# Transposed input loaded by pieces, rotary angles on GpSimd, and three products of zeros in the first unit

### What does this kernel compute?

```python
def rmsnorm(x, g):
    y = xf * lax.rsqrt(jnp.mean(xf * xf, axis=-1, keepdims=True) + EPS)
    return y * g
h = rmsnorm(x, g_mix_pre)
proj = h @ w_in                      # 1024 -> 2048
q, k = apply_partial_rope(...)       # angles = positions * inv_freq, then cos and sin
v = proj[..., 1024:1536]; u = proj[..., 1536:]
mem_n = rmsnorm(mem, g_mem)          # needed by the cross attention of this block
```

### Which lines change?

The host also hands over x transposed (xT), laid out as the kernel wants it. Its four pieces of 256 KB are loaded in turn with the four pieces of the first unit of weights, into the room of y; ScalarE and VectorE split them from there. The transposes of x on TensorE are gone. x itself is loaded later, before the fourth unit of weights, and its squares are summed behind the splits of the next units; so the roots 1/rms come later, and the second to fourth units write to four different PSUM banks and are all computed before the roots are wanted. The gains are the first load of ScalarE's queue, and the constants come as one load behind the second unit. The angles move from VectorE to GpSimd, as 24 steps of which each waits for the one before (three fused operations of an angle become six). Products of zeros, 128x256, stand at two places inside the first unit and one behind it.

```diff
-            for t in range(NT):
-                sp.dma_start(xn[:, t, :], x_in[t * P:(t + 1) * P, :]).then_inc(sem(f"x_in{t}"), 16)
             for i in range(4):
+                sp.dma_start(xraw[:, 2 * i:2 * i + 2, :], xT_in[:, 2 * i:2 * i + 2, :]).then_inc(sem(f"xT_in{i}"), 16)
                 sp.dma_start(raw[:, 0, 512 * i:512 * i + 512], stream[0, :, 512 * i:512 * i + 512])\
                     .then_inc(sem(f"first_in{i}"), 16)
             for j in range(1, RING):
+                if j == 3:
+                    for t in range(NT):
+                        sp.dma_start(xn[:, t, :], x_in[t * P:(t + 1) * P, :]).then_inc(sem("x_in"), 16)
                 sp.dma_start(raw[:, j, :], stream[j, :, :]).then_inc(landed[j], 16)
                 if j == 1:
-                    sp.dma_start(cst[:, CONST_FIRST:], consts_in[:, CONST_FIRST:]).then_inc(sem("cst_in"), 16)
+                    sp.dma_start(cst[:], consts_in).then_inc(sem("cst_in"), 16)
...
         def _(pool):
-            pool.wait_ge(sem("cst_first_in"), 16)
...
+            pool.wait_ge(sem("first_hi"), 1)
+            pool.dma_start(posi[:], pos_in.partition_broadcast(P)).then_inc(sem("pos_in"), 16)
+            pool.dma_start(lam[:], gains_in[:, LAM:]).then_inc(sem("lam_in"), 16)
+            pool.wait_ge(sem("pos_in"), 16)
+            pool.wait_ge(sem("cst_in"), 16)
...
+            def step(ins):
+
+                made[0] += 1
+                ins.then_inc(sem("angles"), 1)
+                pool.wait_ge(sem("angles"), made[0])
+
+            step(nc.gpsimd.tensor_copy(ang, posi[:]))
+            step(nc.gpsimd.tensor_scalar(ang, ang, const("invfreq"), None, ALU.mult))
+
+            def angle(out_, shift, turn):
+
+                step(nc.gpsimd.tensor_scalar(turns, ang, 1.0 / two_pi, turn, ALU.mult, ALU.add))
+                step(nc.gpsimd.tensor_scalar(turns, turns, magic, None, ALU.add))
+                step(nc.gpsimd.tensor_scalar(turns, turns, -magic, None, ALU.add))
+                step(nc.gpsimd.tensor_scalar(part, turns, -c1, None, ALU.mult))
+                step(nc.gpsimd.tensor_tensor(out_[:], part, ang, ALU.add))
...
+                step(nc.gpsimd.tensor_scalar(out_[:], out_[:], shift, 3.1415925, ALU.add, ALU.min))
+                step(nc.gpsimd.tensor_scalar(out_[:], out_[:], -3.1415925, None, ALU.max))
+
+            angle(sinT, 0.0, 0.0)
             power("x0.0")
             power("x0.1")
...
-            pool.wait_ge(sem("norm_sq"), 4)
-            pool.wait_ge(hi_ready, 5)
+            pool.wait_ge(hi_ready, 4)
             pool.dma_start(y[:], mem_in.rearrange("(t p) d -> p t d", p=P)).then_inc(sem("mem_in"), 16)
...
+            pool.wait_ge(unit_done, 2)
             pool.dma_start(gb[:], rows_in[0, :].partition_broadcast(P)).then_inc(sem("gb_in"), 16)
+            angle(cosT, math.pi / 2, 0.25)
...
-            act.dma_start(cst[:, 0:CONST_FIRST], consts_in[:, 0:CONST_FIRST]).then_inc(sem("cst_first_in"), 16)
             act.dma_start(gains[:], gains_in[:, 0:LAM]).then_inc(sem("gains_in"), 16)
-            norm_squares(0, xn, lambda c: chunk(y, c), parts=range(2))
+            act.wait_ge(sem("warm_in"), 1)
+            nc.scalar.activation(small[:, 0:1], gb[:, 0:1], ACT.Copy)
+            x_scratch = kxT[:].rearrange("p (c k) n -> p c (k n)", c=4)
             act.wait_ge(sem("gains_in"), 16)
             for i in range(4):
-                norm_hi(0, xTh, (2 * i, 2 * i + 1))
+                act.wait_ge(sem(f"xT_in{i}"), 16)
+                for kt in (2 * i, 2 * i + 1):
+                    nc.scalar.activation(xTh[:, kt, :], xraw[:, kt, :], ACT.Copy, scale=gain("g_mix_pre", kt))\
+                        .then_inc(sem("norm_hi"), 1)
                 act.wait_ge(sem(f"first_in{i}"), 16)
                 nc.scalar.activation(whi[:, 0, 512 * i:512 * i + 512], raw[:, 0, 512 * i:512 * i + 512],
                                      ACT.Copy).then_inc(sem("first_hi") if i < 3 else hi_ready, 1)
-            for j in range(1, 4):
-                split(j)
+            split(1)
+            split(2)
+            norm_squares(0, xn, lambda c: x_scratch[:, c, :], parts=range(2))
+            split(3)
...
-            act.wait_ge(sem("angles"), 2)
+            act.wait_ge(sem("angles"), ANGLE_STEPS)
             nc.scalar.activation(sinT[:], sinT[:], ACT.Sin).then_inc(sem("trig"), 1)
             nc.scalar.activation(cosT[:], cosT[:], ACT.Sin).then_inc(sem("trig"), 1)
...
             for i in range(4):
-                norm_lo(0, xTh, xTl, (2 * i, 2 * i + 1))
+                dve.wait_ge(sem(f"xT_in{i}"), 16)
+                dve.wait_ge(sem("norm_hi"), 2 * i + 2)
+                for kt in (2 * i, 2 * i + 1):
+                    nc.vector.scalar_tensor_tensor(xTl[:, kt, :], xraw[:, kt, :], gain("g_mix_pre", kt),
+                                                   xTh[:, kt, :], ALU.mult, ALU.subtract)\
+                        .then_inc(sem("xT_ready"), 1)
...
-            angle(sinT, 0.0, 0.0)
             u0 = BASE["in"]
             split(u0 + 1 + RING)
 
-            dve.wait_ge(sem("angles"), 1)
-            angle(cosT, math.pi / 2, 0.25)
...
-            def raw_transposes():
...
+            def zeros():
+
+                nc.tensor.matmul(TB[0][:, 0:256], gb[:, 0:P], gb[:, 0:256], start=True, stop=True)
 
             def first_unit():
...
                 for i in range(5):
+                    if i in (1, 3):
+                        zeros()
                     if i < 4:
...
-            nc.tensor.matmul(TB[0][:, 0:256], gb[:, 0:P], gb[:, 0:256], start=True, stop=True)
-            raw_transposes()
+            zeros()
             u0 = BASE["in"]
             first_unit()
-            second_unit(u0 + 1)
+            zeros()
+            for u in range(u0 + 1, u0 + 4):
+                early_unit(u)
+            pe.wait_ge(sem("cst_in"), 16)
             pe.wait_ge(rstd_ready, pow_at("x0.1") + 1)
             for t in range(NT):
                 ins = nc.tensor.matmul(TB[1][:, P * t:P * t + P], rstd[:, POW_COL[f"x0.{t}"]].broadcast_to([P, P]),
                                        ident, start=True, stop=True)
             ins.then_inc(sem("rstd_wide"), 1)
-            unit(u0 + 2, rows)
-            unit(u0 + 3, rows)
             unit(u0 + 4, columns)
             unit(u0 + 5, columns)
```

More of the change, by code:

```diff
@@ L108 @@
 N_POW = _at
+ANGLE_STEPS = 24
 CONST = {}
@@ L116 @@
     _at += _n
-CONST_FIRST = CONST["zeros"][0]
 N_CONST = _at
@@ L139, in bank_reads, with build @@
     return n
-def build(nc, stream, x_in, mem_in, pos_in, gains_in, rows_in, consts_in, poolm_in, wpool_in, retm_in,
+def build(nc, stream, x_in, xT_in, mem_in, pos_in, gains_in, rows_in, consts_in, poolm_in, wpool_in, retm_in,
           hgm_in, cmpw_in, cmps_in, out):
@@ L163, in build @@
         x2 = sb(ctx, "x2", [P, KT, 2 * S], F32R)
+        xraw = y[:].rearrange("p t n -> p (t n)").rearrange("p (k n) -> p k n", k=KT)
         xTh, xTl = x2[:, :, 0:S], x2[:, :, S:2 * S]
@@ L348, in bank, with first_bank @@
             return (u - base) % 2
+        def first_bank(u):
+            return (G[0], G[1], DB[0], DB[1])[u]
         def pow_at(name):
@@ L441, in load_row @@
                 pool.dma_start(gb[:], rows_in[r, :].partition_broadcast(P)).then_inc(sem("gb_in"), 16)
+            pool.wait_ge(sem("first_hi"), 1)
[3 more added lines that the diff above has]
+            pool.wait_ge(sem("cst_in"), 16)
+            two_pi = 2.0 * math.pi
+            c1, c2 = 201 / 32, 2029 / 2 ** 20
@@ new lines, in _ @@
+            c3 = two_pi - c1 - c2
+            magic = 12582912.0
+            ang, turns, part = qraw[:, 0, 0:S], qraw[:, 1, 0:S], qraw[:, 0, S:2 * S]
+            made = [0]
+            def step(ins):
[10 more added lines that the diff above has]
+                step(nc.gpsimd.tensor_tensor(out_[:], part, ang, ALU.add))
+                step(nc.gpsimd.tensor_scalar(part, turns, -c2, None, ALU.mult))
+                step(nc.gpsimd.tensor_tensor(out_[:], part, out_[:], ALU.add))
+                step(nc.gpsimd.tensor_scalar(part, turns, -c3, None, ALU.mult))
+                step(nc.gpsimd.tensor_tensor(out_[:], part, out_[:], ALU.add))
+                step(nc.gpsimd.tensor_scalar(out_[:], out_[:], shift, 3.1415925, ALU.add, ALU.min))
+                step(nc.gpsimd.tensor_scalar(out_[:], out_[:], -3.1415925, None, ALU.max))
@@ L443, in _ @@
+            angle(sinT, 0.0, 0.0)
             power("x0.0")
             power("x0.1")
-            pool.wait_ge(hi_ready, 2)
-            pool.dma_start(posi[:], pos_in.partition_broadcast(P)).then_inc(sem("pos_in"), 16)
-            pool.dma_start(lam[:], gains_in[:, LAM:]).then_inc(sem("lam_in"), 16)
-            pool.wait_ge(sem("norm_sq"), 4)
-            pool.wait_ge(hi_ready, 5)
+            pool.wait_ge(hi_ready, 4)
             pool.dma_start(y[:], mem_in.rearrange("(t p) d -> p t d", p=P)).then_inc(sem("mem_in"), 16)
-            pool.dma_start(poolm[:], poolm_in).then_inc(sem("poolm_in"), 16)
@@ L454, in _ @@
```

(50 more changed lines are left out.)

### Where does the old version spend its time?

The page is one execution under the profiler, slowest core; times in us unless marked ns, Lnnn a source line. Parts: engine busy times, 40 slices in busy tenths (PEclk is TensorE's granted clock), DMA queues, the critical chain, the costliest instruction groups (busy, mean ns, idle before and its releaser), DMA issues.

```text
span 1019.8 us, 17235 instructions
## 1 busy us (share of the span) xinstructions
PE 1008.9 (99%) x6914; PEld 905.6 (89%) x6914; DVE 761.3 (75%) x1041; ACT 539.2 (53%) x757; POOL 31.8 (3%) x49
## 2 busy tenths in 40 slices
PE   8999999999999999999999999999999999999997
PEld 7999899898888889998888888889999988888885
DVE  6888587698887457897788888447788869888632
ACT  6876485574544346865464544336534365454431
POOL 1100000000000001000000000001000100000000
PEclk9999999999999999999999999999999999999999
DMA  9833554266555546443345555555434237555521
GB/s 342 349 135 134 197 198 152 86 226 209 205 185 188 204 165 269 176 157 126 125 165 206 203 177 197 206 181 208 166 130 166 84 129 248 201 197 178 201 83 42
DMA packets 27293, 183.41 MB, mean 180 GB/s; under 512 B 3200, under 2 KB 3472, under 8 KB 6112
## 3 DMA queue, kind: packets, MB, share of 16 engines
q1 hardware_dynamic: 25056, 175.01, 48.0%
q0 software_dynamic: 1744, 7.16, 1.9%
q10 hardware_dynamic: 432, 0.37, 0.1%
HBM read 181.48 MB, written 1.05 MB: 179 GB/s over the span
## 4 chain that ended last, share of the span: by engine, by line
PE 99%; ACT 1%; DVE 0%; issue 0%; ACTq 0%
PE GT L1918 11%; PE D L1918 11%; PE GT L1881 10%; PE GT L1882 9%; PE GT L1883 9%; PE D L1881 8%; PE D L1883 8%; PE D L1882 8%; PE GT L1924 6%; PE D L1924 5%; PE D L2652 1%; PE GT L2088 1%; PE GT L2146 1%; PE D L2510 1%; PE GT L2525 1%; PE GT L2107 1%
## 5 line engine op out<-in xcount | busy, mean ns | idle before, releaser
L1033 DVE TENSOR_TENSOR s_wlo<-s_raw,s_whi 128x2048 fp32r<-128x2048 f32 (+1 forms) x164 | 355.5, 2170 | 97.4 <-ACT s_whi L516 95.8
L516 ACT ACTIVATE s_whi<-s_raw 128x2048 fp32r<-128x2048 f32 (+1 forms) x164 | 298.0, 1820 | 140.5 <-PE D L1883 86.1
L1918 PE MATMUL GT<-s_x,s_whi 128*128 128x512 f32 x512 | 124.4, 390 | 0.0
L1918 PE MATMUL D<-s_x,s_whi 128*128 128x512 f32 x480 | 116.4, 390 | 0.0
L1918 PEld LDWEIGHTS GT<-s_x,s_whi 128*128 128x128 f32 x512 | 93.6, 188 | 17.3
L1881 PE MATMUL D<-s_whi,s_hTh 128*128 128x512 f32 x264 | 103.0, 390 | 0.0
L1883 PE MATMUL D<-s_whi,s_hTl 128*128 128x512 f32 x264 | 102.7, 389 | 0.0
L1882 PE MATMUL D<-s_wlo,s_hTh 128*128 128x512 f32 x264 | 102.7, 389 | 0.0
L1918 PEld LDWEIGHTS D<-s_x,s_whi 128*128 128x128 f32 x480 | 87.8, 188 | 16.3
L1881 PE MATMUL GT<-s_x,s_whi 128*128 128x256 f32 x336 | 94.6, 282 | 0.0
L1883 PE MATMUL GT<-s_x,s_wlo 128*128 128x256 f32 x336 | 93.4, 278 | 0.0
(11 more groups left out here) (409 smaller groups left out, 1788.6 us busy)
## 6 DMA issues: line engine op xcount, KB each, us to landing
s_raw<-in_stream SPq DMA_DIRECT2D x164, 1024.0 KB, 4.8
s_gb<-in_rows POOLq DMA_DIRECT2D x4, 512.0 KB, 4.1
s_xn<-in_x SPq DMA_DIRECT2D x2, 512.0 KB, 4.6
s_raw<-in_stream SPq DMA_DIRECT2D x4, 256.0 KB, 6.6
s_y<-in_mem POOLq DMA_DIRECT2D x1, 1024.0 KB, 10.2
s_w<-in_cmpw POOLq DMA_DIRECT2D x1, 1024.0 KB, 10.9
s_poolm<-in_poolm POOLq DMA_DIRECT2D x1, 768.0 KB, 12.1
s_retd<-in_retm POOLq DMA_DIRECT2D x1, 768.0 KB, 5.2
```

What stands on the lines that cost most here:

```text
L516: nc.scalar.activation(high(u, n), raw[:, u % RING, 0:n], ACT.Copy)\
L1033: nc.vector.tensor_tensor(low(u, n), raw[:, u % RING, 0:n], high(u, n), ALU.subtract)\
L1918: return nc.tensor.matmul(o[:, f, :], high_block(u, kt, f), x2[:, kt, :], start=start, stop=stop)
```

### How fast was the old version?

| | |
|---|---|
| median of 3 runs | 1021.79 us (1020.87 to 1022.98) |
| the profiled execution's own time | 1022.37 us |
| its span in the profile | 1019.8 us |
| TensorE matmul busy | 1008.9 us (99%) |
| VectorE busy | 761.3 us (75%) |
| ScalarE busy | 539.2 us (53%) |
| GpSimd busy | 31.8 us (3%) |
| the chain that ended last | 99% TensorE |

### What did the forecast say?

The prediction took TensorE to bound the kernel, so that only the start could give time back: 2.5 - 0.4 - 0.1 = 2.0 us off 1021.8, for 1019.8 us, range 1018.0 to 1021.8.

### What happened to the run time?

The kernel now needs 1.3% more time.

The changed kernel took 1035.46 us (1034.22 to 1036.33, 4 runs) against 1022.13 us of the kernel before beside it: 13.3 us slower, ratio 1.0131 with a 95% interval of 1.0115 to 1.0147. The profiled execution took 1036.03 us, with a span of 1034.2 us against 1019.8 us.

The account below looks back on a forecast made before the run.

Parts of the forecast that it names:

- the moved angle work: Rotary angles, VectorE to GpSimd: VectorE's part called off the path; GpSimd's 24 steps must end before ScalarE's sines; no charge.
- The rival: GpSimd steps over 1 us each, roots queued behind first angle, fourth to seventh units waiting 4.5 us: 1024.2 us; slower 0.11.
- The first product: Start of TensorE's first unit: first product that counts near 7.0 us instead of 9.51 us, 2.5 us earlier.
- the gains: First load of ScalarE's queue: issued near 0.75 us, expected to land between 5.1 and 5.9 us instead of near 6.4 us.
- the whole first unit shift by its lead: First unit on TensorE: pieces land no slower than ScalarE splits them, so all of it moves 2.5 us earlier.
- the second unit's weights: Second unit's 1 MB, behind the same 2 MB as before: may not land 2.5 us sooner; charged 0.1 us.
- the added products of zeros: Three products in and behind the first unit: up to 0.85 us each, partly filling waits; charged 0.4 us together.

### Why was the prediction wrong?

**The outcome and its cause.** I forecast 1019.8 us, 2 us less than before, with a range of 1018.0 to 1021.8 us; the kernel took 1035.46 us against 1022.13 us. The cause is the move of the rotary angles to GpSimd, where the 24 dependent steps took 33.5 us and ended at 51.85 us. With the angles alone put back on VectorE the changed kernel took 1022.57 us; with the angles alone moved to GpSimd the kernel before took 1035.63 us, though there the chain also began 7 us later than in the change, when the positions had landed.

**The step that failed: the moved angle work was put at nothing.** The prediction called the angle work off the path and compared when ScalarE would be free for the sines, near 36 us, with the end of VectorE's angles at 35.1 us in the kernel before. That is the end on the engine that no longer does the work; it gave no duration for the 24 steps on GpSimd and no term in the sum. They ended at 51.85 us. They took 33.5 us together (17.2 and 16.3 us for the two angles), 1.4 us each; VectorE's 18 fused steps had taken 6.8 us (3.8 and 3.0 us). Behind the chain stand the sines, the squares of mem, their roots, the scaling and the transposes, all in a row.

**The rival was named but priced far too low.** The prediction said that steps of over 1 us would cost 4.5 us, for 1024.2 us (its own terms, 1019.8 and 4.5, make 1024.3), and gave "slower" a chance of 0.11. It named only the roots behind the first angle, not the wait for mem behind the second, nor the clock. The steps did take over 1 us on average and the loss was 13.3 us. In the traces, whose spans differ by 14.4 us, it adds up so: TensorE waited 5.3 us for the splits behind the late roots, and 3.4 and 0.2 us for the late mem and rope; and behind the waits it ran at the lower clock. There its products followed each other every 0.213 us instead of every 0.118 us, some 20 of them after the first wait (1.9 us) and some 21 after the second (2.0 us), and the transposes took 3.17 us instead of 1.91 us. Together 14.1 us, of which 5.2 us come from the clock: 0.50 (1.2 GHz) in these stretches, and 1.00 in all of them before. This extra did not grow with the wait. With the roots made earlier, TensorE had one wait of 11.95 us; behind it the transposes took 3.67 us instead of 1.91 us, the clock was back at 1.00 from 60 us, and the span was 13.1 us longer in all.

**Why the steps were long: VectorE held GpSimd up.** A step alone takes 0.40 to 1.08 us. In the changed kernel a step issued while VectorE subtracts two operands from SBUF (2.29 us) ends about its own length after it: 0.7 us for the steps of 0.73 to 0.85 us, 0.26 us for the one of 0.40 us. So it takes up to 2.8 us, while the subtraction keeps its 2.29 us. With one operand of these subtractions taken from PSUM, which leaves out the true low part of seven units but keeps the number and size of the instructions, the steps had their short times but for two of about 1.2 us, the two angles took 21.7 us instead of 33.5 us, and the kernel took 1021.94 us against 1021.25 us of the kernel before beside it (ratio 0.9997 to 1.0016). The chain still ended at 40.80 us there, 5.7 us later than VectorE's in the kernel before, and that cost next to nothing: 24 steps on GpSimd were bearable, long steps were not. The loads were not it: with the roots made earlier there was a stretch of 5 us with the DMA engines 0.88 busy and VectorE idle, and each step in it was short. The Trainium skill, in "SBUF — State Buffer", section "Who interferes with whom", says that a VectorE instruction with two SBUF inputs contends with a GpSimd instruction that reads SBUF, while one with at most one SBUF input, outside its 2-port modes, does not. The traces agree on both halves: up to 2.8 us beside the subtraction from SBUF, 0.73 to 0.86 us beside the one with an operand in PSUM. The prediction took GpSimd's time as a matter of GpSimd alone. In the kernel before VectorE was 17.4 of 20 us busy from 20 to 40 us, 11.3 us of it with these subtractions, and that was to be read there.

**It was the end of the chain, not the order.** With the two roots moved into the middle of the first angle, TensorE's first wait vanished and its second grew from 3.4 to 11.95 us; the kernel took 1034.45 us. Nor was it the load of mem, which GpSimd issues behind the first angle and so at 32.97 us instead of 24.51 us: it landed 5.5 us after its issue, and ScalarE came to the squares of mem only at 52.52 us, straight from the sines.

**The gain at the start was real and bought nothing.** The first product, forecast at 7.0 us, came even earlier, at 6.19 us against 9.51 us: the gains had landed by 4.62 us, not at 5.1 to 5.9 us. Two smaller steps failed behind it. The prediction had the whole first unit shift by its lead, with the pieces landing no slower than ScalarE splits; ScalarE waited 0.52 and 0.76 us for the last two pieces of xT, and TensorE finished the first unit at 14.61 us against 16.01 us, so 1.4 of 3.3 us were left. And the second unit's weights were charged at 0.1 us. Before, ScalarE began their split at 12.96 us directly behind its earlier work; after, it stood idle 2.29 us and began at 13.80 us, when they had landed. So TensorE waited 1.15 us and began the second unit at 15.76 us instead of 16.01 us, and 3.1 of 3.3 us were gone.

Nor did an earlier second unit help. With the positions' and lambda's loads (256 KB) put later and the angles on VectorE, it began at 15.06 us, and still the kernel took 1023.09 us. By the traces a second limit stands behind the first: the fourth unit's weights, behind x in the queue, were split only from 21.79 us (21.92 us with the late positions), where before it was 18.03 us. VectorE's angles and splits follow these: with the angles on VectorE it ended the second angle at 37.6 us instead of 35.1 us and the two splits behind it at 42.0 us instead of 39.5 us. The scaling of mem and the rope products came behind them, and TensorE waited 0.6 us (1.0 us with the late positions) ahead of the seventh unit. The change also asks for 1 MB more, xT beside x, in a time when the DMA engines are full (their share is 1.00 from 20 to 40 us before, 1.02 with the angles on VectorE); that this megabyte is what delays those weights is argued and wasn't tried alone.

**The zeros.** I charged 0.4 us for the added products of zeros. With the angles on VectorE the kernel took 1022.66 us without and 1022.57 us with them: nothing. TensorE finished the first unit at 13.96 us without and at 14.34 us with them, and then waited for the second unit's weights in both.

**Left open.** With the angles back on VectorE the kernel is still slower than before by a ratio of 1.0005 to 1.0023, about 1.1 us. The profiled execution was its fastest (1021.35 us) and doesn't show where that goes.

### What carries over to other kernels?

Before work is moved to an "idle" GpSimd, give it a duration there and look at what VectorE does in the same stretch: beside subtractions with two SBUF inputs a step here cost the rest of that operation as well, and a chain of dependent steps paid it again and again. Compare the end of the moved chain with its consumer's time, and follow the consumers to TensorE: the waits of 3.4 us and more here brought about 2 to 3 us each at the lower clock, those of 1.5 us nothing. And where the start of a unit is brought forward, ask when the next unit's data lands: here the lead ran into a full DMA queue and was lost within one unit.

### What did the runs show of the hardware that I had not expected?

On 128x256 float32 GpSimd took 0.73 us to add two tensors and 0.85 us for an operation with one constant, but 0.40 us for a multiplication and addition with two constants in one instruction, and 1.08 us for an addition and a minimum in one. The number of operations in an instruction didn't give its time.

The blocking went mostly one way. VectorE's subtraction of 128x2048 took 2.29 us throughout the changed kernel's start, also where it began at 43.35 us while a GpSimd step was at work until 43.83 us. Its sums of squares (128x512), of 0.68 us alone, did stretch beside GpSimd steps: one took 0.88 us in the changed kernel, one 1.23 us where the subtractions read PSUM.
